# Gathering with row parts stationary in every expert step, and scattering three bf16 parts with a pick built by comparison

## The diff under test

Every step now gathers as the first one did: the parts of the rows are the stationary operand and the pick moves, so the gathered rows come out turned; the copy to SBUF and its four transposes go. For the scatter, the tables of places and shares are turned once in step 0 and cut into three bf16 parts (`routes`). In each step four small matmuls (`choose`, in the middle of W2) take the expert's row of both tables; VectorE compares the places with each partition's slot number for a 0/1 `pickT` in bf16, and sums the slot's share (`y_share`). ScalarE and VectorE scale y by the share and cut it into three bf16 parts, and the scatter adds the three products. The weighted pick by tokens and its transposes go. The scatter of step 0, which adds the b2 rows by their shares, and the last one keep the fp32 form.

```diff
...
+    CHOOSE_AT = 2
...
+        y_parts = [at(where["actT"] + 4 * HALF // 2 * q, f"y_part{q}", [P, HALF], BF16) for q in range(2)]
+        routes, pickT, y_low = row(where["h"] + 4 * 2 * D, where["h"] + 4 * 3 * D,
+                                   ("routes", [P, 2, T], BF16), ("pickT", [P, T], BF16), ("y_low", [P, HALF], BF16))
+        y_parts = [t[:] for t in (*y_parts, y_low)]
+        route_cut = [at(where[name], f"route_cut{q}", [2 * NE, T], dt) for q, (name, dt) in
+                     enumerate((("gmin", BF16), ("uclip", BF16), ("sig", F32), ("actT", BF16)))]
...
-                    act.wait_ge(act_ready, i + 1)
-                    act.wait_ge(gathered, i + 2)
-                    act.activation(sig[:], bank[3][:], ACT.Copy).then_inc(rows_copied, 1)
-                act.wait_ge(wpick_turned, i + 2)
-                act.wait_ge(spread, i * 2 + 2)
-                act.wait_ge(h_added, i + NT + 2)
-                act.activation(wpickT[:], bank[0][:, 0:T], ACT.Copy).then_inc(wpickT_ready, 1)
                 act.wait_ge(slots_free, (i + 1) * SLOTS)
                 if not last:
-                    act.activation(y[:], bank[2][:], ACT.Copy).then_inc(y_ready, 1)
+                    act.wait_ge(choice_taken, i * 2 + 2)
+                    act.activation(y_parts[0], bank[2][:], ACT.Copy, scale=y_share[:]).then_inc(y_cut_act, 1)
+                    act.wait_ge(y_cut_dve, i * 2 + 1)
+                    act.activation(y_parts[1], y[:], ACT.Copy).then_inc(y_cut_act, 1)
                 else:
                     left, right = slice(0, HALF // 2), slice(HALF // 2, HALF)
+                    act.wait_ge(y_cut_dve, i * 2)
...
+            dve.wait_ge(turned, 2)
+            high, mid, remains, low = route_cut
+            link(dve.tensor_copy(high[:], bank[3][0:2 * NE, 0:T]))
+            for r in range(MAX_ROUNDS):
+                dve.tensor_scalar(slot_col[:, r * NE:(r + 1) * NE], ones_b[:, 0:NE], bank[3][:, HALF - 1:HALF],
+                                  float(CAP * r), ALU.mult, ALU.add)
+            dve.memset(slot_col[:, MAX_ROUNDS * NE:STEPS], 1.0)
+            link(dve.tensor_tensor(remains[:], bank[3][0:2 * NE, 0:T], high[:], ALU.subtract))
+            link(dve.tensor_copy(mid[:], remains[:]))
+            link(dve.tensor_tensor(low[:], remains[:], mid[:], ALU.subtract))
+            for q, part in enumerate((high, mid, low)):
+                for j in range(2):
+                    ins = dve.tensor_copy(routes[NE * q:NE * (q + 1), j, :], part[NE * j:NE * (j + 1), :])
+            ins.then_inc(routes_ready, 1)
...
-                dve.wait_ge(slots_free, i * SLOTS + EARLY_SLOT + 1)
-                for t, rows in TILES:
-                    ins = dve.tensor_scalar(wpick[0:rows, t, :], slot_no[0:rows, :],
-                                            pos[0:rows, t, bass.ds(i, 1)], share[0:rows, t, bass.ds(i, 1)],
-                                            ALU.is_equal, ALU.mult)
-                ins.then_inc(wpick_ready, 1)
...
+                    make_xgT(i + 1)
+                dve.wait_ge(choice_made, i + 1)
+                dve.tensor_scalar(pickT[:], bank[0][:, 0:T], slot_col[:, bass.ds(i, 1)], None, ALU.is_equal
+                                  ).then_inc(choice_taken, 1)
+                dve.wait_ge(choice_taken, i * 2 + 1)
+                dve.scalar_tensor_tensor(out=wpickT[:], in0=bank[1][:, 0:T], scalar=1.0, in1=pickT[:], op0=ALU.mult,
+                                         op1=ALU.mult, accum_out=y_share[:]).then_inc(choice_taken, 1)
                 if not last:
                     make_b1_pick(i + 1)
+                    dve.wait_ge(choice_taken, i * 2 + 2)
+                    dve.wait_ge(y_cut_act, i * 2 + 1)
+                    dve.scalar_tensor_tensor(out=y[:], in0=bank[2][:], scalar=y_share[:], in1=y_parts[0], op0=ALU.mult,
+                                             op1=ALU.subtract).then_inc(y_cut_dve, 1)
+                    dve.wait_ge(y_cut_act, i * 2 + 2)
+                    dve.tensor_tensor(y_parts[2], y[:], y_parts[1], ALU.subtract).then_inc(y_cut_dve, 1)
...
-            def gather_first():
-
-                pe.wait_ge(pick_ready, 1)
+            def gather(step):
+
+                pe.wait_ge(pick_ready, step + 1)
                 for c in range(KD):
                     dst = bank[3][:, c * CAP:(c + 1) * CAP]
                     for t in range(2):
@@ -1471,25 +1481,44 @@
                                     pick[0:32 * PARTS, 2, :], start=False, stop=True, skip_group_check=True)
                 ins.then_inc(gathered, 1)
 
-            def gather(step):
-
-                pe.wait_ge(pick_ready, step + 1)
-                for t in range(2):
+            def turn_routes():
+
+                pe.wait_ge(xgT_ready, 1)
+                for j, table in enumerate((pos, share)):
+                    for t, rows in TILES:
+                        pe.matmul(bank[3][NE * j:NE * (j + 1), t * P:t * P + rows], table[0:rows, t, 0:NE],
+                                  ident[0:rows, 0:rows], start=True, stop=True, skip_group_check=True)
+                pe.matmul(bank[3][:, HALF - 1:HALF], slot_no[:], ident[:, 0:1], start=True, stop=True,
+                          skip_group_check=True).then_inc(turned, 1)
+
+            def choose():
+
+                for j in range(2):
+                    for m in range(2):
+                        ins = pe.matmul(bank[j][CAP * m:CAP * (m + 1), 0:T], b1_pick[0:PARTS * NE, :],
+                                        routes[0:PARTS * NE, j, :], start=True, stop=True, skip_group_check=True)
+                ins.then_inc(choice_made, 1)
+
+            def scatter_parts():
+
+                for c in range(KD // 2):
                     for q in range(PARTS):
                         for m in range(2):
-                            pe.matmul(bank[3][CAP * m:CAP * (m + 1), :], pick[:, t, :], x_parts[:, q, t, halves(m)],
-                                      start=(t == 0 and q == 0), stop=False, skip_group_check=True)
-                for m in range(2):
-                    ins = pe.matmul(bank[3][CAP * m:CAP * (m + 1), :], pick[0:32 * PARTS, 2, :],
-                                    xs_parts[0:32 * PARTS, halves(m)], start=False, stop=True, skip_group_check=True)
-                ins.then_inc(gathered, 1)
-
-            def turn_gathered(step):
-
-                pe.wait_ge(rows_copied, step)
-                for q in range(FOUR):
-                    ins = pe.transpose(bank[3][:, q * P:(q + 1) * P], xg_rows[:, :, q], ident[:])
-                ins.then_inc(gathered_turned, 1)
+                            r, b = slice(CAP * m, CAP * (m + 1)), KD // 2 * m + c
+                            ins = pe.matmul(residual(b), y_parts[q][r, c * P:(c + 1) * P], pickT[r, 0:SEQ], start=False,
+                                            stop=False, skip_group_check=True)
+                ins.then_inc(spread, 1)
+
+            def scatter_parts_samples():
+
+                for c in range(KD // 2):
+                    for q in range(PARTS):
+                        for m in range(2):
+                            r = slice(CAP * m, CAP * (m + 1))
+                            at_c = (0 if m else T) + c * NS
+                            ins = pe.matmul(bank[2 * m][:, at_c:at_c + NS], y_parts[q][r, c * P:(c + 1) * P],
+                                            pickT[r, SEQ:T], start=(q == 0), stop=(q == PARTS - 1), skip_group_check=True)
+                ins.then_inc(spread, 1)
...
+                        turn_routes()
                     in_pieces = in_halves(QUADS * i + k // FOUR) if type(i) is int else tail
                     if k % (2 if in_pieces else FOUR) == 0:
                         filled(k // FOUR, (k % FOUR) // 2)
@@ -1596,28 +1626,30 @@
                     ins.then_inc(slots_free, 1)
                 if started:
                     pe.wait_ge(wpickT_ready, 1)
-                pe.wait_ge(y_ready, i + 1)
-                scatter()
+                    scatter()
+                    pe.wait_ge(h_added, NT + 1)
+                else:
+                    pe.wait_ge(y_cut_dve, i * 2)
+                    scatter_parts()
                 pe.wait_ge(gmin_ready, i + 1)
                 if started:
-                    pe.wait_ge(h_added, NT + 1)
-                scatter_samples()
+                    scatter_samples()
+                else:
+                    scatter_parts_samples()
                 pe.wait_ge(act_ready, i + 1)
                 pe.wait_ge(uclip_ready, i + 1)
                 for c in range(HALF // P):
                     ins = pe.transpose(bank[1][:, c * P:(c + 1) * P], act_rows[:, :, c], ident[:])
                 ins.then_inc(act_turned, 1)
+                if started:
+                    pe.wait_ge(routes_ready, 1)
                 if not (tail and phase == LAST - 1):
                     gather(i + 1)
-                pe.wait_ge(wpick_ready, i + 2)
                 pe.wait_ge(h_added, i + NT + 2)
```

(105 more changed lines are left out.)

3 lines of the change are left out of this document (removed).

## The computation

```python
def moe(x, w_r, b_r, w1, b1, w2, b2):
    ...
    combine = jnp.sum(jax.nn.one_hot(top_i, N_EXPERTS, dtype=F32) * gw[..., None], axis=1).astype(x.dtype)
    out = jnp.zeros_like(xt)
    for e in range(N_EXPERTS):
        hdn = xt @ w1[e] + b1[e]
        gate = jnp.minimum(hdn[:, :D_FF_EXPERT], SWIGLU_LIMIT)
        up = jnp.clip(hdn[:, D_FF_EXPERT:], -SWIGLU_LIMIT, SWIGLU_LIMIT)
        act = (up + 1.0) * gate * jax.nn.sigmoid(SWIGLU_ALPHA * gate)
        out = out + combine[:, e:e + 1] * (act @ w2[e] + b2[e])
    return out.reshape(B, T, D)
```

## Where the time went without the edit

| what | value |
|---|---|
| time, median of 3 runs | 1075.96 us (1074.65 to 1076.16) |
| span of the profiled execution | 1073.2 us |
| TensorE matmul busy | 1047.9 us (98%) |
| VectorE, ScalarE busy | 271.8 us, 166.0 us |
| DMA share, 200 to 1000 us | 1.00 to 1.01 in every stretch of 100 us, 429 to 432 GB/s |
| DMA share, 124 to 128 us; 148 to 152 us | 0.69; 1.01 |
| TensorE idle until a ring transfer landed | 13.3 us in 10 waits |
| TensorE granted clock over the span | 0.998 |
| step 0: W1 from, W2 from | 124.81 us, 145.50 us |
| step 0: VectorE's first clamp | 139.21 us, 0.69 us long |

### One profiled run, no edit

One profiled execution on the slowest core, in us unless ns is written; L12 is line 12 of the kernel. 1 busy time (PEld: TensorE's weight loads), 2 busy tenths in 40 slices (PEclk: granted clock), 3 DMA queues, 4 the chain that ended last, 5 costly groups with the idle time before them and its releaser, 6 DMA issues.

```text
span 1073.2 us, 14429 instructions
## 1 busy us (share of the span) xinstructions
PE 1047.9 (98%) x5874; PEld 493.4 (46%) x5874; DVE 271.8 (25%) x755; ACT 166.0 (15%) x298; POOL 17.4 (2%) x26
## 2 busy tenths in 40 slices
PE   9999999999999999999999999999999999999997
PEld 7873544444444444444444444434444333334466
DVE  6673611111111111111111111111111111111143
ACT  3631411111111110011111011111111011001134
POOL 1100200000000000000000000000000000000001
PEclk9999999999999999999999999999999999999999
DMA  9976899999999999999999999999999999999931
GB/s 328 379 289 245 316 423 431 428 431 429 429 431 431 426 428 431 431 433 432 431 429 429 429 429 427 431 429 430 431 432 434 431 431 431 431 423 428 423 142 41
DMA packets 28667, 426.97 MB, mean 398 GB/s; under 512 B 4480, under 2 KB 5504, under 8 KB 10200
## 3 DMA queue, kind: packets, MB, share of 16 engines
q1 hardware_dynamic: 28632, 426.45, 94.2%
HBM read 424.61 MB, written 1.43 MB: 397 GB/s over the span
## 4 chain that ended last, share of the span: by engine, by line
PE 81%; DMA 18%; DVE 1%; ACT 0%; issue 0%; SPq 0%; ACTq 0%
PE bank L1592 31%; PE bank L1628 18%; DMA ring<-in_w 17%; PE bank L1499 5%; PE bank L1259 4%; PE bank L1480 3%; PE bank L1703 3%; PE bank L1340 3%; PE bank L1526 2%; PE bank L1608 2%; PE bank L1491 2%; PE bank L1272 1%; PE bank L1615 1%; PE bank L1570 1%; PE bank L1426 1%; PE bank L1483 1%
## 5 line engine op out<-in xcount | busy, mean ns | idle before, releaser
L1592 PE MATMUL bank<-ring,xgT 128*64 128x512 f32 x2040 | 445.7, 593 | 13.5 <-DMA ring<-in_w 13.3
L1592 PEld LDWEIGHTS bank<-ring,xgT 128*64 128x64 f32 x2040 | 146.1, 137 | 294.3 <-issue 266.0
L1628 PE MATMUL bank<-ring,actT 128*64 128x512 f32 x1024 | 233.6, 599 | 0.4 <-ACT actT L692 0.4
L1140 DVE TENSOR_SCALAR wpick<-slot_no,pos,share 128x128 f32<-128x128 f32 (+1 forms) x96 | 27.1, 339 | 378.6 <-PE bank L1592 378.6
L1628 PEld LDWEIGHTS bank<-ring,actT 128*64 128x64 f32 x1024 | 68.0, 136 | 115.0 <-issue 110.6
L690 ACT ACTIVATE sig<-gmin 128x512 f32<-128x512 f32 x32 | 20.1, 630 | 438.6 <-DVE gmin L1146 438.6
L1078 DVE TENSOR_TENSOR xgT<-bank,vecT 128x512 f32<-128x512 f32 x32 | 22.1, 691 | 208.8 <-PE bank L1491 208.0
L1499 PE MATMUL bank<-wpickT,y 64*128 64x256 f32 x528 | 66.2, 390 | 0.5 <-ACT y L706 0.5
L1499 PEld LDWEIGHTS bank<-wpickT,y 64*128 64x128 f32 x528 | 48.3, 187 | 31.6 <-issue 26.0
L703 ACT ACTIVATE y<-bank 128x512 f32<-128x512 f32 x31 | 18.5, 597 | 227.3 <-PE bank L1628 227.3
L1146 DVE TENSOR_SCALAR gmin<-bank 128x512 f32<-128x512 f32 x32 | 22.1, 692 | 106.3 <-PE bank L1592 106.3
(11 more groups left out here) (289 smaller groups left out, 614.3 us busy)
## 6 DMA issues: line engine op xcount, KB each, us to landing
ring<-in_w SPq DMA_DIRECT2D x53, 4096.0 KB, 33.9
ring<-in_w SPq DMA_DIRECT2D x85, 2048.0 KB, 31.1
w_in<-in_w_in SPq DMA_DIRECT2D x3, 2048.0 KB, 13.3
w_out<-in_w_out SPq DMA_DIRECT2D x1, 4096.0 KB, 23.9
w_pg<-in_w_pg SPq DMA_DIRECT2D x4, 1024.0 KB, 23.6
w_in<-in_w_in SPq DMA_DIRECT2D x3, 512.0 KB, 6.9
h<-in_x_prompt SPq DMA_DIRECT2D x1, 1024.0 KB, 8.7
w_pp<-in_w_pp SPq DMA_DIRECT2D x1, 1024.0 KB, 9.1
```

The source lines that it names most:

```text
L1140: ins = dve.tensor_scalar(wpick[0:rows, t, :], slot_no[0:rows, :], pos[0:rows, t, bass.ds(i, 1)], share[0:rows, t, bass.ds(i, 1)], ALU.is_ ...
L1592: ins = pe.matmul(bank[part][r, :], xgT[:, (k % FOUR) * W1_QUADS + k // FOUR, :], w[:, c:c + HALF], start=False, stop=(k == W1_SLOTS - 1), ...
L1628: ins = pe.matmul(bank[2][CAP * m:CAP * (m + 1), :], actT[:, half:half + CAP], pair[:, c:c + HALF], start=(f == 0), stop=(f == FF // P - 1 ...
```

## Expected

The weight stream was taken to bound the expert loop until the landing at 956.4 us; -1.45 - 1.45 - 0.6 = -3.5 us behind it, against 1.5 us lost in step 0, net -2.0: 1074.0 us, range 1071.5 to 1077.0.

## Timing with the edit

The edit cost 0.85% of the run time.

The changed kernel takes 1084.62 us (median of 4 runs, 1083.96 to 1085.31) against 1075.31 us (1074.6 to 1076.16): ratio 1.0085, 95% interval 1.0071 to 1.0099. It is 9.3 us slower. The profiled executions have spans of 1083.2 us and 1073.2 us.

What follows compares the result with a forecast made beforehand.

Steps and rivals of the forecast that it cites:

- TensorE's saving counts behind the landing at 956.4 us: Expert loop's end: after that weight landing, the rest of step 29, step 30 and step 31 gain 3.5 us.
- the 3.5 us: TensorE's gain behind the 956.4 us landing: 1.45 us, again 1.45 us, and 0.6 us in step 31.
- the 2.9 us forecast for steps 29 and 30: The two savings of 1.45 us each that TensorE was to make in the last steps before step 31.
- a saving of 0.6 us: Step 31, which gathers nothing: TensorE was to save about 0.6 us there.
- The step, -1.45 us: One TensorE step: scatter -0.55, sample products -0.2, gather and transposes changed, choice matmuls +0.25; together about -1.45 us.
- The delay in step 0, 2.5 to 3 us for W2 and 1.5 us for the stream: Step 0: turning and cutting route tables starts W2 2.5 to 3 us later; the weight stream loses 1.5 us.
- The lower clock as the way to the other side: Last steps: longer weight waits lower TensorE's clock, outweighing 3.5 us, about 1078 us; chance of slower by over 0.2%: 0.10.

## Review

### Why the prediction was wrong

**The main cause was not in the sum.** The prediction added up TensorE's time and the loss in step 0; a longer loop body stood at nothing in it. The change lengthens the body of TensorE's loops from 157 to 212 matmuls a step, 785 to 1060 in the five steps of a pass. Before, a repeated pass of a loop fetched no instructions (420 to 540 us: no packet in the instruction queue); after, every pass does. The whole run goes from 28 to 66 fetches of 16 KB (1.08 MB in 66). The 0.6 MB more are nothing beside 427 MB, but a weight transfer is shared out over 16 DMA rings and has landed only when its slowest ring has, and eight of the rings fall behind while there are fetches. Late in the loop, at the transfer for the second half of step 29's W1, the last ring comes 11.5 us after the first instead of 5.9: these are 5.6 of the 9.7 us by which that transfer lands later. The other 4.1 us are the early rings' and arise in step 0 and ahead of it (below). With the loop body cut to 148 matmuls a step (the gather of the prompt rows, the scatter and the sample products in the loops by the high part alone, all else kept) the fetches fell to 30, the distance to 4.9 us, and the time from 1084.6 to 1077.5 us (three of its seven runs at 1079.9 to 1080.7). It keeps step 0 and the start of the changed kernel, which leaves them as the likely source of the other 2.2 us. Two things show that the gain is not the saved TensorE work. A cut to 180 matmuls a step left 59 fetches, rings 9.8 us apart and 1085.7 us. And within one execution the distance stands still where nothing is fetched: with the body of 148 it was 3.3 us at 400 and at 540 us and 4.8 and 4.9 us at 700 and 960 us, with none fetched within either stretch, while after the change it went from 5.1 to 6.7 us over 9 fetches and from 8.3 to 11.4 us over 17. No row names the rings that carry the fetches; that they are the late ones is inferred.

The size fits: 36 of the 38 extra fetches come before this landing. They take about 1.07 us each in the trace, and spread over eight rings that is 36 x 1.07 / 8 = 4.8 us, where 5.6 us were seen (an estimate). The marks show a little more for each: the distances of the late eight add up to 86.6 us instead of 34.4, which is 1.45 us for each of the 36. The Trainium skill, "Runtime: NRT & Kernel Launch", section "Instruction fetch mechanics", says that the sequencer fetches instructions by its own DMA queue in blocks of 16 KiB and that the cost is mostly hidden. The trace agrees on the block, and TensorE did go on working, but the cost came back through the weights' rings. The same section of the Trainium skill puts TensorE's buffer at 2048 instructions. Here a body of 900 matmuls with their loads, 1800 instructions without its waits and branches, was already fetched again, and one of 1570 was not; that is all these runs say of the limit.

**That TensorE's saving counts behind the landing at 956.4 us.** This step of the prediction failed. It took the transfer for the second half of step 29's W1 to land when it did before, and counted all that TensorE saves behind it, 3.5 us, as won. That landing moved to 966.1 us, and step 31 got a wait of its own, until 1021.15 us. So nothing of the 3.5 us came through: from the landing in step 29 to the gate's first matmul it is 77.1 us (966.12 to 1043.25), before 76.9 (956.41 to 1033.27). Part of the 3.5 us was out of reach even with the old landings: before, the transfer for the second half of step 31's W1 landed at 1010.23 us, 1.4 us ahead of its first matmul at 1011.61, so that only 1.4 of the 2.9 us forecast for steps 29 and 30 could have counted (an estimate from these two times). And the rest of step 31, where a saving of 0.6 us was forecast, became no shorter: from that half of W1 to the gate it is 22.05 us (1021.20 to 1043.25), before 21.66.

**The step, -1.45 us.** Right in sign and near in size: 26.4 instead of 27.57 us from W1 to W1, -1.17. Scatter and sample products gave 0.9 us; 0.7 us of it turned into a wait for VectorE's clamps, which had been hidden behind the longer scatter. Since the stream takes 29.2 us a step (two landings 58.4 us apart), the size could not matter.

**The delay in step 0, 2.5 to 3 us for W2 and 1.5 us for the stream.** The mechanism was right: VectorE cut the route tables and computed the places of the later rounds, which step 0 does not need, ahead of its clamps, and the DMA share fell to 0.53 from 152 to 156 us. Both sizes were too small. W2 started 24.1 us after W1 instead of 20.7, 3.4 us later, and the stream lost about 2.7 us: the first marks of the weight transfers, 1.9 us late at 154 us, were 4.65 us late from 164 us on. With the places of the later rounds moved behind step 0 the kernel took 1082.9 us: that part was worth 1.7 us.

**The start, not foreseen.** The zeroed tile of the warm-up matmuls (idle ones at the start of the kernel) went from 128 to 96 columns; they ended after 2.55 us instead of 3.36, and the first projection ran slower: 11 matmuls from 6 to 10 us instead of 17. W1 of step 0 began 1.8 us later. Ten warm-up matmuls instead of seven brought it back to 124.8 us, but the time only to 1083.8 us, within the spread of the runs.

**The lower clock as the way to the other side.** The prediction named, as one way to lose, that longer weight waits lower TensorE's clock in the last steps. The granted clock did fall after the longer weight waits (to half from 966.2 to 969.6 us, so that half of W1 after the landing at 966.1 us took 8.81 us instead of 7.09). But TensorE still had 0.4 us to wait for the last landing, at 1021.15 us, and behind that half of W1 took 7.11 us. The time ended on the other side by a way that was not named.

### What to carry to other kernels

Where a loop body is replayed while DMA is saturated, count its instructions: replacing few wide matmuls by many small ones can be faster on TensorE and still slow the kernel, because a body that no longer stays on the engine is fetched again in every pass, and here the weights' rings fell behind by it (11.5 us instead of 5.9). Read the row of the instruction queue in the DMA part, by passes of the loop. A transfer is as late as its slowest ring, so a share of 1.00 and the same GB/s do not mean that it lands at the same time. And before work on an engine is priced, see which landing the end really hangs on, and what else the same edit touches (here a warm-up tile and a chain ahead of the first clamps).

### What the runs showed of the hardware

- 38 more fetches of 16 KB, 0.15% of the bytes (36 of them ahead of this landing), put the last ring of a weight transfer 5.6 us further behind the first over 960 us. In the changed kernel eight marks come 9.5 to 11.5 us after the first, and the other eight within 1.0 us of it.
- A distance between the rings, once there, stays while the stream is saturated: before, it was 5.8 us at 700 us and 5.9 us at 960 us, with no fetch between. With idle matmuls added to the kernel before, so that TensorE set the pace, it shrank from 6.7 us at 600 us to 4.0 us at 690 us.
- The mean rate hides it: 430 GB/s and a share of 1.01 from 420 to 540 us with the fetches, 431 GB/s and 1.00 before, without.
- TensorE's jump back to a body that is not held costs its own wait. Its waits after show it at the first matmuls of the body, up to 3.2 us (in total, times, longest); in the kernel before with idle matmuls added it was up to 3.6 us, and neither before nor with the body of 148 was there such a wait:

```profile
...
PE bank L1599 <- issue: 8.7, 3, 3.2
...
```

- A TensorE that waits in step 0 can lose its clock there. Four of the profiled kernels had the same two waits of 0.6 and 1.0 us for VectorE. From 148 to 152 us three of them were granted 0.74 (ten warm-up matmuls), 0.57 (body of 180 matmuls a step) and 0.72 (body of 148); the changed kernel was granted 1.00.
- The slow start is the lower clock. After the change the first projection's matmuls follow each other every 0.44 us until 10.4 us, where the trace's clock records begin at full clock (the clock column shows 1.00 ahead of them too), and every 0.22 us from there: the two levels, 1.2 and 2.4 GHz. Before, the rise came at 6.9 us, and with ten narrow warm-up matmuls at 6.7 us (13.74 us for the first 56 matmuls, instead of 15.29). Ahead of the rise stood the warm-up matmuls and a wait for the first weights, 1.57 us after the change, 0.44 us before and 0.29 us with ten. With the seven narrow ones the rise varied from 8.3 to 10.4 us over five profiled executions.
